# Folding the weighted rows of modulations 2 to 4 onto 64 partitions before TensorE sums them

## The chip, the cores and the metric

One Trainium2 chip, one NeuronCore. The metric is the time of one execution of the kernel on the device, in microseconds; lower is better.

## What is computed

One decoder layer on 512 tokens of width 1024, float32 throughout. It has a mixing half (sparse attention with an indexer, and retention) and a channel half (32 experts, two chosen for each token). What matters here are the six modulation rows, made from one conditioning vector c of 1024 numbers:

```python
mod = jax.nn.silu(c) @ w_ada[l] + b_ada[l]              # w_ada is 1024 x 6144
shift1, scale1, gate1, shift2, scale2, gate2 = jnp.split(mod, 6)
h = rms_norm(x, g_pre_mix) * (1.0 + scale1) + shift1
x = x + gate1 * rms_norm(mixer(h), g_post_mix)          # gate1 is modulation 2
h2 = rms_norm(x, g_pre_ffn) * (1.0 + scale2) + shift2   # shift2 is 3, scale2 is 4
x = x + gate2 * rms_norm(experts(h2), g_post_ffn)       # gate2 is modulation 5
```

## The kernel before

The kernel is written for each engine by hand. A planner (class Plan) writes one list, `steps`, and PE, DVE, ACT and POOL each walk through it, every engine doing its own part of each step, strictly in order, with semaphores between them. The list goes through the input projection in units: a unit is one block of 128 columns or rows of one of nine parts of `w_in` (qi, kw, ka, qa, va, qr, kr, vr, gr; four blocks each but for kw), eight matmuls over the contraction, each in two passes for float32. Behind each unit the list places smaller steps: two indexer scores (`idx`, L935 on PE, L1386 on ACT, L1903 and L1905 on DVE), attention steps (`pv` L990, `pt` L978, `att` L970 on PE and L1920 on DVE, `even` L1928 on DVE and L1407 on ACT), then `sums`, `even`, `keys` (top-k rounds, L1674 and L1675) and, after the last blocks of ka, va and kr, `MOD`.

Modulations 2 to 5 are made in two stages. First DVE multiplies and adds: for each half row of 512 columns (an item `("ada", i)`, i = 4 to 11, modulation m having the items 2m and 2m+1), SP loads 2 MB of `w_ada` into a place of the ring, and DVE runs eight fused multiply-adds of 128x512 (L1576) into one half of `accB`, a tile of 128 partitions by 1024. They are done in three pieces, in the `sums` steps of blocks 0 to 2 of one kind: items 4 and 5 beside qi and ka, 6 and 7 beside qa and va, 8 and 9 beside qr and kr. In the `sums` step of block 3 DVE does nothing. At the end of an item `ada_done` goes up by one. Then PE sums over the 128 partitions in `mod(m)`: two matmuls of `accB` against a matrix of ones, 512 columns each (L928, four passes), into two PSUM banks. DVE then clears `accB` (L1982) and takes the two banks into `G1`, `T2` or `S2` (L1989, L1991, L1993), and POOL loads the bias row of the next modulation into `accB`.

Walking the list, PE does the unit and the matmuls of the steps behind it and comes to `MOD` at once. DVE in the same step of the list waits for ACT's copies of the unit just done (`swap`, L1360) before it rotates it (L1660), then takes the indexer scores or the attention maxima of that step, and comes to `sums` behind those.

SP issues the loads in the order of ITEMS, each after a wait for the former user of its place. `("in", "va")`, `("in", "kr")` and `("in", "gr")` are the three loads of `w_in` behind items 6, 8 and 10. Behind the last one SP waits for `roped` and loads the retention decay into `xs[:, 2048:4096]` (L714).

Of the kernel before, what the change touches and what calls it, by code (L numbers as in the profile page):

```python
# [78 lines left out]
ALU = mybir.AluOpType  # L79
# [16 lines left out]
def last_block(kind):  # L96

    return 0 if kind == "kw" else NB - 1
# [10 lines left out]
            ("in", "va"): 3, ("ada", 7): 0, ("in", "qr"): 1, ("ada", 8): 2, ("in", "kr"): 3, ("ada", 9): 0,  # L109
            ("in", "vr"): 1, ("ada", 10): 2, ("in", "gr"): 3, ("ada", 11): 0, ("out", 0): 1, ("out", 1): 2}  # L110
FIRST_PLACES = (1, 2)


def sharing(item):

    return [other for other in ITEMS[:ITEMS.index(item) + 1] if PLACE_OF[other] == PLACE_OF[item]]


AHEAD_OF = {item: ([("first", 0)] if PLACE_OF[item] in FIRST_PLACES else [None]) + sharing(item)[:-1] for item in ITEMS}
HALVES_IN = {0: 2, 1: KD // PIECES, 2: KD // PIECES, 3: 0}  # L120
LANDED = {item: 16 * (HALVES_IN[PLACE_OF[item]] + len(sharing(item)) - (PLACE_OF[item] == 0)) for item in ITEMS}
LAST_IN = {PLACE_OF[item]: item for item in ITEMS}
ADA_BESIDE = {kind: 4 + i for i, kind in enumerate(k for k in KINDS if k != "kw")}


# [161 lines left out]
def build(nc, t, out):  # L287
# [3 lines left out]
    with ExitStack() as ctx:  # L291
        def sb(name, words, dt=F32, parts=P):
            return ctx.enter_context(nc.sbuf_tensor(name, [parts, words], dt))

        def sem(name):
            return ctx.enter_context(nc.semaphore(name))
# [6 lines left out]
        xs = sb("xs", NB * D)  # L303
# [5 lines left out]
        accB, G1, S2, T2 = (rows[:, i * D:(i + 1) * D] for i in range(4))  # L309
# [15 lines left out]
        ones = cst[:, C_ONES:C_ONES + P]  # L325
# [4 lines left out]
        va = work[:, 4096:6144].rearrange("p (b e) -> p b e", b=NB)  # L330
# [14 lines left out]
        def tail(s):  # L345
            return ring[:, s * SLOT + CHUNK:(s + 1) * SLOT]
# [3 lines left out]
        gr = tail(3).rearrange("p (b e) -> p b e", b=NB)  # L350
# [8 lines left out]
        def first_rows(half, j):  # L359

            home = (ring[:, FIRST_PLACES[j // 2] * SLOT + j % 2 * 2048:FIRST_PLACES[j // 2] * SLOT + (j % 2 + 1) * 2048]
                    if half == 0 else tail(j))
            return home.rearrange("p (k m n) -> p k m n", k=KD // PIECES, m=2)
# [39 lines left out]
        x_in, decay_in = sem("x_in"), sem("decay_in")  # L403
        cst_in, c_in, pre_in, post_in = sem("cst_in"), sem("c_in"), sem("pre_in"), sem("post_in")
        landed = [sem(f"landed{s}") for s in range(RING)]
        ada_done = sem("ada_done")
# [15 lines left out]
        mod_done, mod_ready = sem("mod_done"), sem("mod_ready")  # L422
# [65 lines left out]
        def bank(use):  # L488
            return ps[plan.bank[use]]
# [29 lines left out]
        def take(pe, use):  # L519
            for earlier in plan.before[use]:  # L520
                pe.wait_ge(*read_out(earlier))
            return ps[plan.bank[use]]

        def used_up(item):

            kind, what = item
            if kind == "first":
                return ada_done, what + 1
            if kind == "ada":
                return ada_done, what - 1  # L530
            if kind == "in":
                return unit_done, plan.unit[("unit", what, last_block(what))] + 1
            return (wout_half, 1) if what == 0 else (wout_done, NB)
# [64 lines left out]
        def land(eng, item):  # L598
            eng.wait_ge(landed[PLACE_OF[item]], LANDED[item])

        FIRST_LANDED = [first_in[0], landed[FIRST_PLACES[0]], first_in[1], landed[FIRST_PLACES[1]]] + first_in[2:6]
        FIRST_HALVES = first_in[6]

        def iT(h, j):
            at = (0, 512, 896, 1152)[j] + (h % 2) * 1280
            return retbuf[:, at:at + S - j * P]

        zero = cst[:, C_ZERO:C_ZERO + 1]
        eps = cst[:, C_EPS:C_EPS + 1]

# [66 lines left out]
        def _(sp):  # L677
# [4 lines left out]
            def first(half):  # L682
                for j in range(PIECES):
                    for r in range(KD // PIECES):
                        row = w_ada[:, j * KD // PIECES + r, 0:2 * D].rearrange("p (m n) -> p m n", m=2)
                        sp.dma_start(first_rows(half, j)[:, r, :, :], row[:, :, half * 512:(half + 1) * 512]).then_inc(  # L686
                            FIRST_LANDED[half * PIECES + j], 16)

            def first_units(half, signal):
                k = slice(half * FIRST_K, (half + 1) * FIRST_K)  # L690
                sp.dma_start(chunk(("in", "qi"))[:, k, :], w_in[:, k, COL["qi"]:COL["qi"] + 512]).then_inc(signal, 16)
                sp.dma_start(kw_chunk[:, k, :], w_in[:, k, COL["kw"]:COL["kw"] + KW]).then_inc(signal, 16)

            first(0)
            first_units(0, FIRST_HALVES)
            first(1)
            first_units(1, landed[0])
            for item in ITEMS[1:]:
                kind, what = item
                s = PLACE_OF[item]  # L700
                if AHEAD_OF[item][-1] is not None:
                    sp.wait_ge(*used_up(AHEAD_OF[item][-1]))
                if kind == "ada":
                    sp.dma_start(chunk(item), w_ada[:, :, what * 512:(what + 1) * 512]).then_inc(landed[s], 16)
                elif kind == "in":
                    sp.dma_start(chunk(item), w_in[:, :, COL[what]:COL[what] + 512]).then_inc(landed[s], 16)
                else:
                    half = slice(what * KD // 2, (what + 1) * KD // 2)
                    sp.dma_start(out_rows(what), w_out[:, half, :]).then_inc(landed[s], 16)
                if item == ("ada", 4):  # L710
                    sp.dma_start(cst[:, SOON_CONST:], t["cst"][:, SOON_CONST:]).then_inc(cst_in, 16)
                if (kind, what) == ("in", "gr"):
                    sp.wait_ge(roped, len(plan.rope))
                    sp.dma_start(xs[:, 2048:4096], t["decay"]).then_inc(decay_in, 16)  # L714
            sp.wait_ge(sc_done, plan.sc[("idx",) + IHEADS[-1]] + 1)
            sp.dma_start(w_router[:, :, 0:NG], w_grp).then_inc(router_in, 16)
            sp.dma_start(w_router[:, :, NG:NG + NE], w_exp).then_inc(router_in, 16)
            for e in (0, 3):
                sp.wait_ge(*used_up(LAST_IN[e]))
                load_gate_up(sp, e, e, gu_in[e])  # L720
# [90 lines left out]
        def _(pe):  # L811
# [87 lines left out]
            for b in range(NB):  # L899
                pe.wait_ge(x_n, b + 1)  # L900
                for k in range(FIRST_K):
                    mm = turn_in(k, b)
# [19 lines left out]
            land(pe, ("in", "qi"))  # L922

            def mod(m):
                pe.wait_ge(ada_done, 2 * m)
                for n in range(2):
                    o = take(pe, ("MOD", m, n))
                    pe.matmul(o[:, :], ones, accB[:, n * 512:(n + 1) * 512], start=True, stop=True).then_inc(mod_done, 1)  # L928
# [613 lines left out]
        def _(dve):  # L1542
            v = nc.vector
# [22 lines left out]
            def ada(i, piece, pieces):  # L1566

                m, half = i // 2, i % 2
                acc = accB[:, half * 512:(half + 1) * 512]
                w = chunk(("ada", i))  # L1570
                if piece == 0:
                    land(dve, ("ada", i))
                    if half == 0:
                        dve.wait_ge(bias_in, 16 * (m - 1))
                for k in range(piece * KD // pieces, (piece + 1) * KD // pieces):
                    ins = v.scalar_tensor_tensor(out=acc, in0=w[:, k, :], scalar=sc_[:, k:k + 1], in1=acc,  # L1576
                                                 op0=ALU.mult, op1=ALU.add)
                    if k < KD - 1:
                        link(ins)
                if piece == pieces - 1:  # L1580
                    ins.then_inc(ada_done, 1)
# [300 lines left out]
            for s in steps:  # L1882
# [13 lines left out]
                elif s[0] == "idx":  # L1896
                    b, h = s[1:]
                    i = IHEADS.index((b, h))
                    m, n = mask_of(b), (b + 1) * P
# [11 lines left out]
                elif s[0] == "att":  # L1911
                    u = s[1]
                    b, h = AHEADS[u]
                    n = (b + 1) * P
# [14 lines left out]
                elif s[0] == "sums":  # L1929
                    kind, b = s[1:]  # L1930
                    if kind == "kw":
                        dve.wait_ge(x_n, NB)
                        reduce_angles(1, posf)
                        finish_angles(1)
                    elif b < NB - 1:
                        ada(ADA_BESIDE[kind], b, NB - 1)
                elif s[0] == "keys":
                    select_keys({"qa": 4, "va": 3, "qr": 3, "kr": 2}.get(s[1], 0))
                elif s[0] == "ret":
                    h = s[1]  # L1940
                    if h == 0:
                        dve.wait_ge(decay_in, 16)
                    if h == 1:
                        dve.wait_ge(o_done, NH)
                    if h >= 2:
# [1 line left out]
                    for j in range(NB):  # L1947
                        n = S - j * P
# [3 lines left out]
                elif s[0] == "reto":  # L1952
# [8 lines left out]
                    if h == 2:  # L1961
                        for g in range(3):
                            Rg = Rsb[:, 0:NB - 1, g * RDH:(g + 1) * RDH]
                            ins = v.tensor_tensor(Rg, Rg, gr[:, 0:NB - 1, g * RDH:(g + 1) * RDH], ALU.mult)
# [13 lines left out]
                elif s[0] == "MOD":  # L1978
                    m = s[1]
# [5 lines left out]
                    for n in range(2):  # L1985
                        c = slice(n * 512, (n + 1) * 512)
                        o = bank(("MOD", m, n))
                        if m == 2:
                            ins = v.tensor_tensor(G1[:, c], o, G1[:, c], ALU.mult)  # L1989
                        elif m == 3:  # L1990
                            ins = v.tensor_copy(T2[:, c], o)  # L1991
                        elif m == 4:
                            ins = v.scalar_tensor_tensor(out=S2[:, c], in0=o, scalar=1.0, in1=S2[:, c], op0=ALU.add,  # L1993
                                                         op1=ALU.mult)
# [134 lines left out]
            for n, c in enumerate(HALVES):  # L2129
                dve.wait_ge(squared, 2 * NB + b + 1 + n)  # L2130
                ins = v.tensor_tensor(last[:, 1, c], ps[SUM_BANK[b] + n][:, :], G2[:, c], ALU.mult)
# [136 lines left out]
```

## Time and profile before

| | before |
|---|---|
| median of 3 runs | 661.7 us (658.8 to 664.02) |
| the profiled execution | 658.94 us, span 657.0 us |
| PE, matmuls | 626.6 us busy, 95% of the span |
| DVE | 374.1 us, 57% |
| ACT | 204.2 us, 31% |
| POOL | 101.3 us, 15% |
| granted TensorE clock, mean | 0.994 |
| the chain that ended last | PE 77%, DVE 8%, DMA 5%, SP's queue 5% |

"Busy" is the time in which an engine executed something; a matmul's end is modelled, so the listed length of a matmul (592 ns for a pass of 512 columns) is longer than what a pass adds to a row of them, which the chain of waits shows better. The chain of waits follows the work that ended last back from the last instruction, at each step to what released it. In the timeline a bracket shows how long the engine was idle before the instruction and who ended that.

### The profile page before, as it was taken

Reading aid. Unit: us, or ns where it says so; the run is one execution under the profiler, and the core shown is the slowest. Engines: PE = TensorE matmul, PEld = TensorE weight load, DVE = VectorE, ACT = ScalarE, POOL = GpSimd, SP = SyncE. Lnnn points to the kernel's source line nnn. Section 1 sums busy time; section 2 is a strip of 40 time slices with the busy share of each in tenths; the row PEclk is TensorE's granted clock in tenths of the full one; section 3 lists DMA queues with packets and bytes.
Section 4 is the critical chain, followed back from the end, with each engine's and each line's share of the span. In section 5 each row is a group of like instructions: output and inputs, shape, how many; then the busy total and the mean of one; then the engine's idle time right before and its main releaser. Section 6 shows DMA issues by size and latency. Waiting matters only on the chain.

```text
span 657.0 us, 7129 instructions
## 1 busy us (share of the span) xinstructions
PE 626.6 (95%) x2417; PEld 298.3 (45%) x2417; DVE 374.1 (57%) x717; ACT 204.2 (31%) x411; POOL 101.3 (15%) x96
## 2 busy tenths in 40 slices
PE   6999999999999999999999998989999999999784
PEld 4764444444444444556644564434343454433231
DVE  6848968998897753346852469743223242232045
ACT  7206434344444535421121350113122131222022
POOL 1006433300223320000000001021211212111001
PEclk9989999999999999999999999999999999999998
DMA  9996551514306080240497559599999999999997
GB/s 333 382 384 223 196 200 56 196 59 137 121 5 251 1 290 32 95 170 33 161 384 318 223 215 381 212 404 391 420 420 420 420 421 419 419 416 414 408 412 175
DMA packets 52135, 174.44 MB, mean 265 GB/s; under 512 B 9577, under 2 KB 9729, under 8 KB 41730
## 3 DMA queue, kind: packets, MB, share of 16 engines
q1 hardware_dynamic: 45024, 160.26, 62.8%
q0 software_dynamic: 6160, 12.10, 5.6%
q10 hardware_dynamic: 914, 1.61, 0.7%
q8 instruction: 20, 0.33, 0.2%
q14 instruction: 17, 0.14, 0.1%
HBM read 168.17 MB, written 15.21 MB: 279 GB/s over the span
## 4 chain that ended last, share of the span: by engine, by line
PE 77%; DVE 8%; DMA 5%; SPq 5%; issue 2%; ACT 1%; DVEq 0%; ACTq 0%
PE psum L1154 16%; PE psum L820 16%; PE psum L821 11%; PE psum L1215 9%; PE psum L1013 8%; SPq L686 2%; DMA ring<-in_w_down_exp 2%; PE psum L1124 2%; PE psum L970 2%; DMA ring<-in_w_ada 2%; PE psum L978 2%; PE psum L990 2%; DVE score L1905 1%; SPq L591 1%; PE psum L953 1%
## 5 line engine op out<-in xcount | busy, mean ns | idle before, releaser
L820 PE MATMUL psum<-hT,ring 128*128 128x512 f32 (+1 forms) x320 | 135.7, 576 | 0.1
L820 PEld LDWEIGHTS psum<-hT,ring 128*128 128x128 f32 x320 | 59.6, 190 | 68.4 <-issue 60.1
L1154 PE MATMUL psum<-ring,hT 128*64 128x512 f32 (+2 forms) x320 | 85.3, 595 | 4.2 <-DMA ring<-in_w_up_exp 3.8
L821 PE MATMUL psum<-ring,hT 128*128 128x512 f32 x192 | 85.2, 597 | 0.0
L2026 DVE TENSOR_SCALAR work<-work 128x256 f32<-128x256 f32 x16 | 4.6, 290 | 96.8 <-PE psum L1164 71.0
L1576 DVE SCALAR_TENSOR_TENSOR rows<-ring,sm,rows 128x512 f32<-128x512 f32 x64 | 55.8, 872 | 1.7
L1360 ACT ACTIVATE both_bufs<-psum 32x512 f32<-32x512 f32 (+2 forms) x68 | 38.3, 563 | 59.2 <-PE psum L820 55.7
L821 PEld LDWEIGHTS psum<-ring,hT 128*128 128x128 f32 x192 | 35.7, 190 | 44.5 <-issue 44.2
L1466 ACT ACTIVATE work<-psum 128x256 f32<-128x256 f32 x17 | 6.5, 383 | 142.8 <-PE psum L1154 142.8
L1154 PEld LDWEIGHTS psum<-ring,hT 128*64 128x64 f32 (+2 forms) x320 | 28.0, 137 | 48.2 <-issue 45.9
L1215 PE MATMUL psum<-ring,work 128*64 128x512 f32 (+1 forms) x160 | 40.1, 598 | 1.2 <-ACT work L1472 1.2
L2200 POOL DMA_INDIRECT pair_rows<-work,pid_t x16 | 16.0, 1000 | 146.9 <-DVE work L2038 146.9
L1154 PE MATMUL psum<-both_bufs,hT 128*64 128x512 f32 (+1 forms) x64 | 28.2, 593 | 2.1 <-issue 2.1
L2153 POOL TENSOR_TENSOR both_bufs<-both_bufs 128x512 f32<-128x512 f32 (+1 forms) x13 | 17.2, 1320 | 78.5 <-ACT both_bufs L1360 78.5
L2038 DVE TENSOR_SCALAR work<-psum,sinT 128x512 f32<-128x512 f32 x17 | 12.8, 751 | 28.9 <-PE psum L1215 24.4
L1154 PE MATMUL psum<-rows,hT 128*64 128x512 f32 (+1 forms) x64 | 28.1, 593 | 1.0 <-ACT hT L1459 1.0
L2028 DVE RECIPROCAL work<-work 128x256 f32<-128x256 f32 x16 | 28.1, 1753 | 0.6
L1154 PE MATMUL psum<-xs,hT 128*64 128x512 f32 x64 | 28.2, 594 | 0.0
L1013 PE MATMUL psum<-ring,hT 128*128 128x512 f32 x64 | 28.0, 593 | 0.0
L1013 PE MATMUL psum<-ring,work 128*128 128x512 f32 x64 | 28.0, 593 | 0.0
L1674 DVE MAX8 sm<-score 128x8 f32<-128x256 f32 (+2 forms) x48 | 26.7, 556 | 1.2
L1920 DVE CUSTOM_DVE_ANT_0 xs<-psum,score 128x256 f32<-128x256 f32 (+2 forms) x24 | 12.4, 554 | 24.9 <-PE psum L970 24.8
(328 smaller groups left out, 907.5 us busy)
## 6 DMA issues: line engine op xcount, KB each, us to landing
ring<-in_w_down_exp SPq DMA_DIRECT2D x20, 1024.0 KB, 21.3
ring<-in_w_ada SPq DMA_DIRECT2D x8, 2048.0 KB, 13.1
ring<-in_w_in SPq DMA_DIRECT2D x7, 2048.0 KB, 8.9
ring<-in_w_gate_exp SPq DMA_DIRECT2D x12, 1024.0 KB, 18.7
ring<-in_w_up_exp SPq DMA_DIRECT2D x12, 1024.0 KB, 22.5
ring<-in_w_ada SPq DMA_DIRECT2D x16, 512.0 KB, 10.7
ring<-in_w_gate_exp SPq DMA_DIRECT2D x16, 512.0 KB, 14.9
ring<-in_w_up_exp SPq DMA_DIRECT2D x16, 512.0 KB, 14.5
```

The lines of the kernel that those rows point to most:

```text
L686: sp.dma_start(first_rows(half, j)[:, r, :, :], row[:, :, half * 512:(half + 1) * 512]).then_inc(FIRST_LANDED[half * PIECES + j], 16)
L820: return pe.matmul(o[:, at], w[:, k, b * P:(b + 1) * P], hT3[:, k, at], **ends)
L821: return pe.matmul(o[:, :], hT3[:, k, b * P:(b + 1) * P], w[:, k, :], **ends)
L1013: mm = pe.matmul(o[:, :], mixed, w[:, k, n * 512:(n + 1) * 512], start=(half == 0 and k == 0), stop=(half == 1 and k == KD // 2 - 1))
L1154: mm = pe.matmul(o[rows, :], XT[u % 2][:, k, rows], both(GU_SLOT[place])[:, k, :, :], start=(k == 0), stop=(k == KD - 1))
L1215: mm = pe.matmul(o[rows, :], HT[u % 2][:, i, rows], down_of(DOWN_SLOT[place])[:, i, n * 512:(n + 1) * 512], start=(i == 0), stop=(i == KF ...
L1360: ins = a.activation(SWAPPED[r % 2][here, at], bank(s)[there, at], ACT.Copy)
L1576: ins = v.scalar_tensor_tensor(out=acc, in0=w[:, k, :], scalar=sc_[:, k:k + 1], in1=acc, op0=ALU.mult, op1=ALU.add)
L1674: link(v.max(top8, m))
L2028: v.reciprocal(e, e).then_inc(gu_step, 1)
L2153: g.tensor_tensor(other, other, trig[table][:, 1, at], ALU.mult).then_inc(crossed, 1)
L2200: g.indirect_dma_start(out=y_dram, out_offset=bass.IndirectOffsetOnAxis(ap=pid_t[:, u:u + 1], axis=0), in_=YO[u % 2], in_offset=None, boun ...
```

## The change

For modulations 2, 3 and 4 (FOLDED; modulation 5 stays as it was) the halves of `accB` are folded. When the second item of the modulation is done, SP issues two transfers inside SBUF: of each half, the part on the other 64 partitions is copied across, `accB[64:128, 0:512]` to partitions 0 to 63 of a new tile `OTHER_HALF` (in `xs`, where the decay comes later) and `accB[0:64, 512:1024]` to its partitions 64 to 127. In the `sums` step of block 3 of ka, va and kr, DVE waits for both transfers and adds `OTHER_HALF` to `accB`, two additions of 64x512, and raises `ada_done` once more. PE's `mod(m)` now waits for that count. It then runs four matmuls of 64 rows and 256 columns, in turn from partitions 0 to 63 and 64 to 127, into the same two banks. SP issues the transfers ahead of the loads of va, kr and gr, and holds the load of the decay until DVE's last addition is done. The counts of `ada_done` and `decay_in` are renumbered (`summed(i)`).

```diff
--- before.py
+++ after.py
@@ -109,6 +109,7 @@
             ("in", "va"): 3, ("ada", 7): 0, ("in", "qr"): 1, ("ada", 8): 2, ("in", "kr"): 3, ("ada", 9): 0,
             ("in", "vr"): 1, ("ada", 10): 2, ("in", "gr"): 3, ("ada", 11): 0, ("out", 0): 1, ("out", 1): 2}
 FIRST_PLACES = (1, 2)
+FIRST_FOLD = 2
 
 
 def sharing(item):
@@ -118,8 +119,14 @@
 
 AHEAD_OF = {item: ([("first", 0)] if PLACE_OF[item] in FIRST_PLACES else [None]) + sharing(item)[:-1] for item in ITEMS}
 HALVES_IN = {0: 2, 1: KD // PIECES, 2: KD // PIECES, 3: 0}
+def summed(i):
+
+    return i - 1 + i // 2 - FIRST_FOLD
+
+
 LANDED = {item: 16 * (HALVES_IN[PLACE_OF[item]] + len(sharing(item)) - (PLACE_OF[item] == 0)) for item in ITEMS}
 LAST_IN = {PLACE_OF[item]: item for item in ITEMS}
+FOLDED = {"ka": 2, "va": 3, "kr": 4}
 ADA_BESIDE = {kind: 4 + i for i, kind in enumerate(k for k in KINDS if k != "kw")}
 
 
@@ -527,7 +534,7 @@
             if kind == "first":
                 return ada_done, what + 1
             if kind == "ada":
-                return ada_done, what - 1
+                return ada_done, summed(what)
             if kind == "in":
                 return unit_done, plan.unit[("unit", what, last_block(what))] + 1
             return (wout_half, 1) if what == 0 else (wout_done, NB)
@@ -605,6 +612,7 @@
             at = (0, 512, 896, 1152)[j] + (h % 2) * 1280
             return retbuf[:, at:at + S - j * P]
 
+        OTHER_HALF = xs[:, 3072:3584]
         zero = cst[:, C_ZERO:C_ZERO + 1]
         eps = cst[:, C_EPS:C_EPS + 1]
 
@@ -691,6 +699,11 @@
                 sp.dma_start(chunk(("in", "qi"))[:, k, :], w_in[:, k, COL["qi"]:COL["qi"] + 512]).then_inc(signal, 16)
                 sp.dma_start(kw_chunk[:, k, :], w_in[:, k, COL["kw"]:COL["kw"] + KW]).then_inc(signal, 16)
 
+            def fold(sp, m):
+                sp.wait_ge(ada_done, summed(2 * m + 1))
+                sp.dma_start(OTHER_HALF[0:64, :], accB[64:128, 0:512]).then_inc(decay_in, 16)
+                sp.dma_start(OTHER_HALF[64:128, :], accB[0:64, 512:1024]).then_inc(decay_in, 16)
+
             first(0)
             first_units(0, FIRST_HALVES)
             first(1)
@@ -698,6 +711,8 @@
             for item in ITEMS[1:]:
                 kind, what = item
                 s = PLACE_OF[item]
+                if item in (("in", "va"), ("in", "kr"), ("in", "gr")):
+                    fold(sp, {"va": 2, "kr": 3, "gr": 4}[what])
                 if AHEAD_OF[item][-1] is not None:
                     sp.wait_ge(*used_up(AHEAD_OF[item][-1]))
                 if kind == "ada":
@@ -711,6 +726,7 @@
                     sp.dma_start(cst[:, SOON_CONST:], t["cst"][:, SOON_CONST:]).then_inc(cst_in, 16)
                 if (kind, what) == ("in", "gr"):
                     sp.wait_ge(roped, len(plan.rope))
+                    sp.wait_ge(ada_done, summed(2 * FOLDED["kr"] + 1) + 1)
                     sp.dma_start(xs[:, 2048:4096], t["decay"]).then_inc(decay_in, 16)
             sp.wait_ge(sc_done, plan.sc[("idx",) + IHEADS[-1]] + 1)
             sp.dma_start(w_router[:, :, 0:NG], w_grp).then_inc(router_in, 16)
@@ -922,7 +938,18 @@
             land(pe, ("in", "qi"))
 
             def mod(m):
-                pe.wait_ge(ada_done, 2 * m)
+                if m in FOLDED.values():
+                    pe.wait_ge(ada_done, summed(2 * m + 1) + 1)
+                    rooms = [take(pe, ("MOD", m, n)) for n in range(2)]
+                    for c in range(2):
+                        for n, o in enumerate(rooms):
+                            at, part = slice(64 * n, 64 * n + 64), slice(256 * c, 256 * c + 256)
+                            mm = pe.matmul(o[:, part], ones[at, :], accB[at, n * 512 + 256 * c:n * 512 + 256 * c + 256],
+                                           start=True, stop=True)
+                            if c == 1:
+                                mm.then_inc(mod_done, 1)
+                    return
+                pe.wait_ge(ada_done, summed(2 * m + 1))
                 for n in range(2):
                     o = take(pe, ("MOD", m, n))
                     pe.matmul(o[:, :], ones, accB[:, n * 512:(n + 1) * 512], start=True, stop=True).then_inc(mod_done, 1)
@@ -1934,12 +1961,18 @@
                         finish_angles(1)
                     elif b < NB - 1:
                         ada(ADA_BESIDE[kind], b, NB - 1)
+                    elif kind in FOLDED:
+                        dve.wait_ge(decay_in, 32 * (FOLDED[kind] - FIRST_FOLD + 1))
+                        for n in range(2):
+                            at, part = slice(64 * n, 64 * n + 64), accB[64 * n:64 * n + 64, n * 512:n * 512 + 512]
+                            ins = v.tensor_tensor(part, part, OTHER_HALF[at, :], ALU.add)
+                        ins.then_inc(ada_done, 1)
                 elif s[0] == "keys":
                     select_keys({"qa": 4, "va": 3, "qr": 3, "kr": 2}.get(s[1], 0))
                 elif s[0] == "ret":
                     h = s[1]
                     if h == 0:
-                        dve.wait_ge(decay_in, 16)
+                        dve.wait_ge(decay_in, 32 * len(FOLDED) + 16)
                     if h == 1:
                         dve.wait_ge(o_done, NH)
                     if h >= 2:
```

## Rows read from the trace of the kernel before

**Rows 1.** The page: busy time, share of the span and instructions of each engine.

```profile
PE 626.6 (95%) x2417; PEld 298.3 (45%) x2417; DVE 374.1 (57%) x717; ACT 204.2 (31%) x411; POOL 101.3 (15%) x96
```

**Rows 2.** Chain of waits around modulation 2: start us, length us, what.

```profile
88.29 0.63 PE psum L935 x4
88.92 1.91 PE psum L928 x4
90.83 6.88 PE psum L820 x16
...
100.15 0.69 DVE work L1660
```

**Rows 3.** Timeline around modulation 2: start, length, engine, line, [idle <-releaser].

```profile
86.15 2.33 DVE L1576 SCALAR_TENSOR_TENSOR rows<-ring,sm,rows 128x512 f32<-128x512 f32 x3
...
88.32 0.37 SPq L706 DMA_DIRECT2D ring<-in_w_in  x1
...
91.35 2.46 DVE L1905 SCALAR_TENSOR_TENSOR score<-both_bufs,sm,score 128x256 f32<-128x256 f32 x2
...
94.09 0.91 DVE L1982 MEMSET rows<- 128x1024 f32 x1 [0.28 <-DVE score L1905]
...
100.15 0.69 DVE L1660 TENSOR_TENSOR work<-psum,both_bufs 128x512 f32<-128x512 f32 x1 [4.02 <-ACT both_bufs L1360]
```

**Rows 4.** Chain of waits where the DVE stretch ends.

```profile
137.82 0.50 ACT xs L1407
...
138.45 0.31 PE psum L978
```

**Rows 5.** Timeline around modulation 3.

```profile
151.34 2.32 DVE L1576 SCALAR_TENSOR_TENSOR rows<-ring,sm,rows 128x512 f32<-128x512 f32 x3
...
160.19 0.08 DVE L1920 DVE_READ_ACCUMULATOR2_ANT sm<- 128x1 f32 x1
...
161.01 0.17 DVE L1928 RECIPROCAL sm<-sm 128x2 f32<-128x2 f32 x1 [0.73 <-ACT xs L1396]
```

**Rows 6.** Chain of waits around and behind modulation 3.

```profile
159.12 1.92 PE psum L928 x4
...
169.80 1.18 PE psum L970 x4
170.99 7.06 PE psum L820 x16
```

**Rows 7.** Timeline around modulation 4.

```profile
226.28 2.67 DVE L1576 SCALAR_TENSOR_TENSOR rows<-ring,sm,rows 128x512 f32<-128x512 f32 x3
...
235.80 0.08 DVE L1920 DVE_READ_ACCUMULATOR2_ANT sm<- 128x1 f32 x1
```

**Rows 8.** Chain of waits at modulation 4.

```profile
234.81 1.91 PE psum L928 x4
```

**Rows 9.** Chain of waits, an indexer pair of 64 rows by 512 columns.

```profile
146.63 1.06 PE psum L935 x4
```

**Rows 10.** Instructions of line 2007: durations in ns min/median/max.

```profile
L2007 DVE TENSOR_TENSOR xs<-xs,work x4: 1225/1225/1226, 357.8 to 389.1; 128x1024 f32<-128x1024 f32 x4
```

**Rows 11.** DMA issues: engine, count, KB each, median us to landing.

```profile
ring<-in_w_in SPq DMA_DIRECT2D x7, 2048.0 KB, 8.9
...
cst<-in_cst SPq DMA_DIRECT2D x1, 131.0 KB, 2.3
```

**Rows 12.** Windows, PE alone: stretch, us, PE busy (x), granted clock, DMA share, GB/s.

```profile
41.00:42.00 1.00, 1.00 (x3) 0.61 1.06 385
...
43.00:44.00 1.00, 1.00 (x6) 0.50 1.04 382
...
648.00:649.00 1.00, 0.14 (x1) 1.00 1.09 188
...
652.00:653.00 1.00, 0.00 (x0) 0.60 1.09 217
```

**Rows 13.** Windows, all engines: stretch, us, busy of PE, PEld, DVE, ACT, POOL, clock.

```profile
408.00:412.00 4.00, 1.65 (x10) 0.97 (x8) 3.45 (x22) 0.66 (x2) 0.00 (x0) 1.00 0.48 186
```

## The prediction

> **What bounds the kernel now.** I read the page's busy times first, then the chain of waits in order of time, and then the timeline around the three places that the change touches. PE is busy for 95% of the span [rows 1], so each microsecond that PE loses counts unless it falls into a stretch where PE waits for another engine anyway. There is one such stretch near the change: the chain runs on PE up to 97.7 us, passes over ACT to DVE's rotation at 100.15 us [rows 2], and stays on DVE, one DVE instruction behind the other, until ACT and PE take it back at 137.8 and 138.45 us [rows 4]. Before and behind that it is PE's again: through modulation 3 at 159.12 us and modulation 4 at 234.81 us [rows 6, 8].
>
> The reader should see who stands at the head of that DVE stretch. The rotation at 100.15 us came after DVE had been idle for 4.02 us, and ACT's copies of PE's last unit ended the wait [rows 3]. So the stretch starts when PE has finished the unit behind modulation 2, and a late PE moves all of it.
>
> **The product, removed and added.** Now four passes of 512 columns cost 1.91 us, and the sixteen passes of the unit behind cost 6.88 us [rows 2], or 0.43 us a pass. The new product is eight passes of 256 columns, each worth 0.215 us by its columns. Whether two of 64 rows run side by side can be read from the indexer: its two heads lie on partitions 0 to 63 and 64 to 127, and their four passes of 512 columns cost 1.06 us [rows 9] where 4 x 0.43 = 1.71 us would be due one after the other. So they do run side by side, at 2 x 0.43 us plus 0.2 us. The new product holds the same work, 4 x 0.215 us + 0.2 = 1.06 us. But a unit behind 64-row products costs 7.06 us instead of 6.88 [rows 2, 6]. The gain per modulation is (1.91 + 6.88) - (1.06 + 7.06) = 0.67 us, for three 2.0 us. The bounds: 1.9 us each if everything of the old cost vanished, and -0.2 us if the passes went one after another (8 x 0.215 + 0.2 = 1.92, then 7.06). I take 0.67, since the indexer is the same shape of work.
>
> **The additions.** SBUF plus SBUF, 128x1024, takes 1.225 us [rows 10]; two of 512 columns by half the partitions I price at the same 1.22 us in all, as DVE's time goes by columns. The lower bound, if half the partitions halved it, is 0.6 us.
>
> **The transfers.** Two of 128 KB each, inside SBUF. No row shows one. Item 5 is done at 86.15 + 2.33 = 88.48 us [rows 3], SP is free then (it issued va's load at 88.32 us, behind which nothing was under way), so both are issued by about 89.3 us. The nearest row is a load of 131 KB that landed in 2.3 us; the far bound is a 2 MB load at 8.9 us [rows 11]. DVE comes to the addition only at 93.8 us (91.35 + 2.46) [rows 3]. With 2.3 us they land at 91.6 us, 2 us before they are needed, so I cost them at nothing; with 8.9 us they would land at 98.2 us and cost 4.4 us. For modulations 3 and 4 the items are done at 153.66 and 228.95 us and DVE comes at 160.27 and 235.88 us [rows 5, 7], 6.6 and 6.9 us later, so the cover is larger. The Trainium skill, DMA: Bandwidth & Descriptors, puts the fixed part of any transfer at about 2.0 us; by that figure alone, as an estimate, they would land near 91.3 us plus their bytes, and the sum would be the same as by the row. va's load and item 7's move back by about 1 us, past two issues; both are used two projection kinds later, after more than 30 us. The decay's load moves back by under 1 us and is used when all units but gr's are done.
>
> **The wait that is added.** This is the large term. PE's `mod(m)` used to wait for DVE's item, done one unit earlier. It now waits for an addition that stands behind everything that DVE does in the same step, and that work starts from PE's own last matmuls. PE is ready at the head of L928; behind it on PE is the whole rest of the list.
>
> Modulation 2: PE is ready at 88.92 us [rows 2]. ACT copies the unit, DVE rotates it and takes two indexer scores until 93.81 us, where the clearing now follows [rows 3]. The additions end at 93.84 + 1.22 = 95.06 us, and PE can start at about 95.15 us: a stall of 6.2 us. Less the 0.67 us: +5.55 us on PE. DVE clears and takes the banks behind that and is still done 4 us before the next rotation, which waits for PE's unit and ACT. So the delay passes whole into the DVE stretch, and through it to 138.45 us.
>
> Modulation 3: PE is ready at 159.12 us [rows 6]. DVE ends the maxima at 160.27 us [rows 5], adds until 161.5 us; PE starts at 161.6 us. Stall 2.5 us, less 0.67: +1.8 us. The additions lie partly in DVE's idle 0.73 us before the reciprocal [rows 5], which moves by 0.5 us and is still ahead of PE. PE, ACT and PE again carry the chain behind it [rows 6], so it counts whole.
>
> Modulation 4: PE ready at 234.81 us [rows 8], DVE done with the maxima at 235.88 us [rows 7], additions to 237.1 us, PE at 237.2 us. Stall 2.4 us, less 0.67: +1.7 us.
>
> **The clock.** PE stands still for 6.2 us at modulation 2. The granted clock was full in the microsecond of the last matmul (648 to 649) and fell during 652 to 653 us, some 4 us after it [rows 12]. A pause of 2.1 us inside 408 to 412 us, where PE was busy for 1.65 us, left it full [rows 13]. So I expect it to fall to 1.2 GHz in the long stall and not in the two short ones. What it costs is read at 41 to 44 us, where PE worked on at the lower level for about 3 us [rows 12], losing half of that, 1.5 us; I take 1.6 us. Bounds 0 and 3 us.
> The Trainium skill, TensorE: Matmul & The Clock Gate, Part 1, has the throttled clock as the default which activity releases. By that rule applied to every stall the two short ones would be followed by slow passes as well; that is a rival below, priced from rows 12.
>
> **Sum.** +5.55 + 1.6 + 1.8 + 1.7 = +10.65 us. The profiled execution took 658.94 us, so this would be 669.6 us in its terms. The median of the runs is 661.7 us, 2.8 us above it; with the same 10.65 us that gives 672.3 us, and I forecast 672 us, as the median is what will be measured.
>
> **The rivals.** "Within 1%" means within about 6.6 us of 661.7, which is about what a measurement of this kernel can tell from no change.
>
> 1. The stall at modulation 2 does not cost the clock (the fall comes late or is over before PE resumes): +9.05 us, 670.7 us. For it: one tail is thin evidence on when it falls. Chance 0.17.
> 2. The clock falls in all three stalls, or stays low longer: another 1.6 us each, 675.5 us. For it: at 41 us it fell although PE was listed as busy [rows 12]. Against it: the 2.1 us pause. Chance 0.13.
> 3. The transfers land late, as 2 MB loads do: +4.4 us at modulation 2, about 2 us more at modulation 3, so 676 to 678 us. Against it: the queue is empty when they are issued. Chance 0.07.
> 4. Part of the stall is absorbed, at the DVE stretch or behind modulations 3 and 4, or the additions cost half: about +5 us, 667 us. Against it: DVE is idle for 4.02 us at the head of the stretch, waiting for PE. Chance 0.10.
> 5. Not slower: the additions are ready before PE comes. The place is the `sums` step on DVE; it decides from the point where DVE ends its addition by 88.92, 159.12 and 234.81 us, which is 6.2, 2.5 and 2.4 us earlier than worked out. Then only the 2.0 us of the product remain: 659.7 us. Against it stands DVE's strict order. Chance 0.05.
> 6. The change does not do what it says, the passes running one after another: +2.6 us on the forecast, 675 us, and inside the range; chance 0.05.
>
> My forecast has 0.43.
>
> **How the numbers follow.** Cases 1, 2, 3, 6 and the forecast are all slower by over 1%, together 0.85; case 4 lies about the bound of 668.3 us and case 5 inside it, 0.12 within 1%; a gain of over 1% would take more than the whole product is worth, so of the 0.15 of cases 4 and 5 only 0.03 is put there, for what I have not seen. The range from 666 to 677 us holds the forecast, cases 1, 2, 4, 6 and the nearer half of 3, and leaves out 5.
>
> **What the profile after would show.** The new products: chain entries near 1.1 us (1.9 or more would contradict). PE idle before each, with DVE's addition as releaser, for 6.2, 2.5 and 2.4 us. The granted clock below 1 in the few microseconds behind modulation 2 only. The rotation that stood at 100.15 us at about 107.3 us. DVE not waiting for the transfers. I am wrong if PE finds the additions done, if the DVE stretch starts nowhere near 107 us, or if DVE stands idle before the additions on a transfer.

## The result, and the profile after

| | before | after |
|---|---|---|
| median of 6 runs | 659.62 us (656.74 to 664.02) | 675.25 us (673.5 to 676.89) |
| ratio of the two | | 1.0236 (1.0214 to 1.0258) |
| the profiled execution | 658.94 us, span 657.0 us | 675.96 us, span 674.1 us |
| granted TensorE clock, mean | 0.994 | 0.979 |

The change costs 15.6 us. 672 us had been forecast, +10.65 us; the measured time lies inside the range from 666 to 677 us, at the figure that rival 2 had been given. The forecast had been added to 661.7 us, the median of three runs. The median of six is 659.62 us, so the absolute time comes out about 2 us nearer to the forecast than the change does.

The page of the kernel after, busy time as in [rows 1]. PE executes twelve passes more and is busy for 5.8 us more, though each sum has less work in it:

```profile
PE 632.4 (94%) x2429; PEld 300.8 (45%) x2429; DVE 378.6 (56%) x723; ACT 204.4 (30%) x411; POOL 101.6 (15%) x96
```

The timeline around modulation 2, the counterpart of [rows 3]. L704 and L705 are the transfers, L1968 the additions, L947 the new product, L836 the unit behind it, L1687 the rotation:

```profile
86.88 0.54 SPq L704 DMA_DIRECT2D xs<-rows  x1
87.46 0.60 SPq L705 DMA_DIRECT2D xs<-rows  x1
...
89.73 2.45 DVE L1932 SCALAR_TENSOR_TENSOR score<-both_bufs,sm,score 128x256 f32<-128x256 f32 x2
...
92.22 1.39 DVE L1968 TENSOR_TENSOR rows<-rows,xs 64x512 f32<-64x512 f32 x2
93.66 2.08 PE L947 MATMUL psum<-rows,cst 64*128 64x256 f32 x8 [6.36 <-DVE rows L1968]
...
107.11 0.69 DVE L1687 TENSOR_TENSOR work<-psum,both_bufs 128x512 f32<-128x512 f32 x1 [8.83 <-ACT both_bufs L1387]
```

PE stands still for 6.36 us, released by the additions, which follow the indexer scores without a gap. The rotation that heads the DVE stretch comes at 107.11 us. The DMA issues list the transfers; with 2.3 us to landing they are there at about 90.4 us, before DVE asks:

```profile
xs<-rows SPq DMA_DIRECT2D x6, 128.0 KB, 2.3
```

The timeline at modulations 3 and 4, for [rows 5, 7]:

```profile
167.19 1.38 DVE L1968 TENSOR_TENSOR rows<-rows,xs 64x512 f32<-64x512 f32 x2
...
168.62 2.08 PE L947 MATMUL psum<-rows,cst 64*128 64x256 f32 x8 [2.51 <-DVE rows L1968]
```

```profile
246.87 1.26 POOL L2189 TENSOR_TENSOR ring<-ring,both_bufs 128x512 f32<-128x512 f32 x1
...
247.59 1.79 DVE L1968 TENSOR_TENSOR rows<-rows,xs 64x512 f32<-64x512 f32 x2
...
249.44 1.93 PE L947 MATMUL psum<-rows,cst 64*128 64x256 f32 x8 [2.83 <-DVE rows L1968]
```

The chain of waits, product and unit behind it at the three places, for [rows 2, 6, 8]. The unit was 6.88 us long before:

```profile
93.66 2.08 PE psum L947 x8
95.73 8.94 PE psum L836 x16
...
168.62 2.08 PE psum L947 x8
170.70 9.00 PE psum L836 x16
...
249.44 1.93 PE psum L947 x8
251.37 7.91 PE psum L837 x16
```

Nothing in a unit has changed; it is the clock. Windows of PE alone, columns as in [rows 12], where the granted clock falls and where it returns (0.50 is 1.2 GHz, 1.00 is 2.4 GHz; a value between them is a microsecond with both):

```profile
88.00:89.00 1.00, 0.00 (x0) 1.00 0.85 195
89.00:90.00 1.00, 0.00 (x0) 0.60 0.90 145
...
98.00:99.00 1.00, 1.00 (x2) 0.50 1.04 385
99.00:100.00 1.00, 1.00 (x3) 0.78 1.06 391
```

```profile
167.00:168.00 1.00, 0.00 (x0) 0.85 1.04 350
168.00:169.00 1.00, 0.38 (x2) 0.50 1.03 377
...
174.00:175.00 1.00, 1.00 (x3) 0.73 1.05 395
```

```profile
249.00:250.00 1.00, 0.56 (x4) 0.81 1.02 391
250.00:251.00 1.00, 1.00 (x8) 0.50 1.07 418
...
253.00:254.00 1.00, 1.00 (x4) 0.98 0.95 395
```

It fell to 1.2 GHz at all three places, not at the first alone, and stayed there while PE was at work again. The Trainium skill, TensorE: Matmul & The Clock Gate, Part 1, names the throttled clock as the default that activity releases; the trace agrees with the direction of it, with the low stretches standing behind PE's pauses of 6.36, 2.51 and 2.83 us.

Not every pause of this length is followed by a fall. Later in the layer PE waits for a load of weights, 2.56 us in the kernel before and 2.96 us in the kernel after, and the granted clock stays full through both. The pause before, and then the windows of before and after:

```profile
613.09 3.64 PE L1154 MATMUL psum<-ring,hT 128*32 128x512 f32 x32 [2.56 <-DMA ring<-in_w_up_exp]
```

```profile
610.00:620.00 10.00, 7.44 (x42) 1.00 1.03 406
```

```profile
626.00:636.00 10.00, 7.04 (x41) 1.00 1.03 408
```

Where the time went, from the rows above and those of before:

| us | modulation 2 | 3 | 4 | all |
|---|---|---|---|---|
| PE's wait for the additions | 6.36 | 2.51 | 2.83 | 11.7 |
| clock: product and unit above 1.06 + 7.06 | 2.90 | 2.96 | 1.72 | 7.6 |
| gain of the product as forecast | -0.67 | -0.67 | -0.67 | -2.0 |
| sum | 8.6 | 4.8 | 3.9 | 17.3 |

The two profiled executions differ by 17.0 us, the medians by 15.6 us; single executions of one kernel lie several microseconds apart (656.74 to 664.02 us before). These two differ elsewhere too, by amounts that nearly cancel. The one of before lost 1.7 us to the low clock at 41 to 44 us [rows 12], which the one of after did not. The one of after had to wait longer for a later transfer, seen in the chain of waits, first before and then after:

```profile
404.84 5.70 DMA work<-h_rows,tok_t
```

```profile
420.55 7.43 DMA work<-h_rows,tok_t
```

### The profile page after: what moved, and what is told of

Its sections match the earlier page's. It is cut to its first block, busy times and chain, and to the rows that moved or that the text cites. A ratio compares the mean times of both kernels' runs of the same rounds, so it can differ in the third digit from the quotient of the medians.

```text
span 674.1 us, 7166 instructions
## 1 busy us (share of the span) xinstructions
PE 632.4 (94%) x2429; PEld 300.8 (45%) x2429; DVE 378.6 (56%) x723; ACT 204.4 (30%) x411; POOL 101.6 (15%) x96
## 4 chain that ended last, share of the span: by engine, by line
PE 72%; DVE 10%; SPq 9%; DMA 5%; issue 2%; ACT 2%; DVEq 0%; ACTq 0%
PE psum L836 16%; PE psum L1181 14%; PE psum L837 11%; PE psum L1040 8%; PE psum L1242 7%; SPq L588 4%; DMA ring<-in_w_down_exp 2%; SPq L694 2%; DVE score L1932 2%; PE psum L1151 2%; DMA ring<-in_w_ada 2%; PE psum L997 2%; PE psum L1005 2%; PE psum L1017 2%; SPq L598 1%
## 5 line engine op out<-in xcount | busy, mean ns | idle before, releaser
L836 PE MATMUL psum<-hT,ring 128*128 128x512 f32 (+1 forms) x320 | 139.6, 589 | 0.1
L836 PEld LDWEIGHTS psum<-hT,ring 128*128 128x128 f32 x320 | 60.8, 195 | 71.1 <-issue 62.7
## 6 DMA issues: line engine op xcount, KB each, us to landing
ring<-in_w_ada SPq DMA_DIRECT2D x16, 512.0 KB, 10.7
```

The costliest lines, as they stand in the source:

```text
L836: return pe.matmul(o[:, at], w[:, k, b * P:(b + 1) * P], hT3[:, k, at], **ends)
```

## The experiments

Each run is compared with the kernel before on its own chip. Four questions: is it the product, the wait, or the clock; do the transfers matter; does the order help; what does the clock answer to.

**The product alone.** The kernel before, with the new product in the place of the old one for modulations 2 to 4. There is no transfer and no addition, so half of each sum is left out. The edit, shortened where dots stand:

```diff
                 pe.wait_ge(ada_done, 2 * m)
+                if m < 5:
+                    rooms = [take(pe, ("MOD", m, n)) for n in range(2)]
+                    for c in range(2):
+                        for n, o in enumerate(rooms):
+                            ...
+                            mm = pe.matmul(o[:, part], ones[at, :], ...)
+                            ...
+                    return
                 for n in range(2):
```

> The kernel before with only the new product: eight passes of 64 rows and 256 columns for modulations 2 to 4, no transfer, no addition, no new wait; half of each sum over the partitions is left out. It prices the product alone. Theory (passes run side by side): 1.06 us a product against 1.91, the unit behind 7.06 against 6.88, so -0.67 us each and -2.0 us in all, ratio 0.997, clock full. Rival (passes one after another): +0.5 us in all, ratio 1.001. Rival (64-row products make the clock fall): +5 us or more, clock below 1 behind them.

Measured 657.01 us against 658.32, ratio 0.9981 (0.9967 to 0.9996), which is -1.3 us. The chain of waits there, the three products and the unit behind the last:

```profile
88.32 0.86 PE psum L931 x8
...
157.94 1.14 PE psum L931 x8
...
233.81 1.13 PE psum L931 x8
234.94 7.06 PE psum L821 x16
```

Eight passes of 256 columns in 0.86 to 1.14 us: they run side by side, and the granted clock was full at all three places. Both rivals fall. The interval reaches from -0.3 to -2.2 us, so the times alone do not exclude the 2.0 us that were forecast; the traces put the gain at 1.0 us. It is smaller because both PSUM banks are now taken before the first pass, where the old product used the first while the second was still being read. At modulation 4 PE waited for DVE's read of that bank (0.7 us) and at 3 for ACT's (0.3 us); from the steps ahead to the end of the unit the three places gained 0.85 and 0.3 us and lost 0.2 us.

**The wait alone.** The changed kernel with the old product; DVE's sums go to the spare tile:

```diff
-                            ins = v.tensor_tensor(part, part, OTHER_HALF[at, :], ALU.add)
+                            ins = v.tensor_tensor(OTHER_HALF[at, :], part, OTHER_HALF[at, :], ALU.add)
```

The rest of the edit, not shown, makes `mod(m)` wait for the additions and then run the old two matmuls.

> The changed kernel with the old product: the transfers, the additions (their result goes to the spare tile) and PE's wait are kept, and PE sums all 128 partitions of the unfolded rows by the old four passes. Theory (the loss is the wait and the clock behind it, whatever product stands there): at least as slow as the changed kernel, by 2 us more when the old product is priced at the full clock and by up to 4 at the lower one: +17.6 to +19.6 us on the kernel before, ratio 1.027 to 1.030, with the clock falling at all three places. Rival (64-row products make the clock fall): full clock, waits alone, +11.6 us, ratio 1.018.

Measured 676.21 us against 658.32, ratio 1.0266 (1.0238 to 1.0295), +17.9 us. So no 64-row product is needed for the loss. In its chain of waits the four old passes at the first two places, with the units behind:

```profile
95.38 3.78 PE psum L947 x4
99.16 7.52 PE psum L836 x16
...
170.62 2.47 PE psum L947 x4
173.09 8.09 PE psum L836 x16
```

Together 11.3 and 10.6 us where 8.8 us were taken before [rows 2, 6]: the clock fell here too.

**PE kept at work in the wait.** The changed kernel with products of the identity matrix while DVE adds:

```diff
                 if m in FOLDED.values():
+                    rooms = [take(pe, ("MOD", m, n)) for n in range(2)]
+                    pe.wait_ge(cst_in, 32)
+                    stream(rooms[0], {2: 7, 3: 3, 4: 3}[m])
                     pe.wait_ge(ada_done, summed(2 * m + 1) + 1)
-                    rooms = [take(pe, ("MOD", m, n)) for n in range(2)]
```

> The changed kernel, with 7, 3 and 3 idle products of 512 columns on PE (about 0.86 us each) in the waits of modulations 2, 3 and 4, so that PE works while DVE adds. Theory (waits of 6.4, 2.5 and 2.8 us, and the clock fall that PE's rest brings about): the waits keep their length, the clock stays at its upper level and the units behind fall back to 7.06 us, so about 7.6 us come back from the changed kernel: +9.6 us on the kernel before, ratio 1.015. Rival (the 64-row products themselves make the clock fall): the fall stays, ratio 1.024 as for the changed kernel.

Measured 669.05 us against 658.32, ratio 1.0164 (1.0138 to 1.0189), +10.7 us: about 5 us less than the changed kernel with the same wait. The timeline of PE and its windows:

```profile
87.16 6.28 PE L1027 MATMUL psum<-cst 128*128 128x512 f32 x14
93.60 1.13 PE L949 MATMUL psum<-rows,cst 64*128 64x256 f32 x8 [0.16 <-DVE rows L1970]
```

```profile
86.00:106.00 20.00, 19.84 (x57) 1.00 0.65 224
164.00:178.00 14.00, 13.89 (x46) 1.00 0.69 254
244.00:256.00 12.00, 12.00 (x49) 1.00 0.89 339
```

The product stands at 93.60 us, as in the changed kernel, but the clock is full: this separates the two losses. Less than 7.6 us came back because the three idle products ran over the wait by about 0.5 and 0.7 us at modulations 3 and 4; 6.4 + 3.0 + 3.5 us of waiting less the 2.0 us make the 10.9 us that fit what was measured.

**Part of the filling.** The same with 5, 1 and 1 products.

> As the run whose waits were filled with idle products, but with 5, 1 and 1 of them, so that PE rests about 2.0, 1.6 and 1.9 us in place of 6.4, 2.5 and 2.8. The waits of PE for DVE's additions stay as long as in the changed kernel. Theory (what costs the clock is the length of PE's rest, not the wait): pauses this short leave the clock up, as the pause of 2.1 us in the kernel before did, ratio as with full filling, 1.016. Rival (any pause of that kind can meet a fall, by when in time it comes): the clock falls at one or more of the three places, 1.7 to 3 us each, ratio 1.019 to 1.024.

Measured 669.96 us against 658.64, ratio 1.0182 (1.0145 to 1.0219). The interval holds the full filling's 1.0164 and also a part of the rival's 1.019 to 1.024, so the time does not decide between them. The profile speaks for the theory, in the one execution that it shows. Its timeline has the pauses that were left:

```profile
93.75 1.14 PE L949 MATMUL psum<-rows,cst 64*128 64x256 f32 x8 [1.87 <-DVE rows L1970]
...
165.90 1.13 PE L949 MATMUL psum<-rows,cst 64*128 64x256 f32 x8 [1.20 <-DVE rows L1970]
...
243.85 1.13 PE L949 MATMUL psum<-rows,cst 64*128 64x256 f32 x8 [1.05 <-DVE rows L1970]
```

The granted clock was full behind all three. So pauses of 1.05 to 1.87 us cost nothing here. At the same three places the profiles of the changed kernel, of the wait alone and of the run without transfers (below) show nine pauses of 2.5 us or more and nine falls, and the run with the early additions (below) adds a tenth. The length alone does not decide it, though: 2.56 and 2.96 us elsewhere left the clock full, as shown above. The clock also falls without a long pause. In the kernel after it was at the lower level from 420.3 to 423.7 us, as it was before at 41 to 44 us, and PE had last paused for 0.94 and 0.19 us there. Both times PE had just run sixteen passes of one or two columns; that these brought the fall about is not shown.

**No transfers.** The changed kernel without L704 and L705; DVE adds each part to itself, so the sums come out wrong.

> The changed kernel without the two transfers and without DVE's wait for them; DVE adds each half row's own part to itself, so half of the sum is left out and the rest counted twice. SP's wait for the item stays. Theory (the transfers land before DVE comes): the same time as the changed kernel, ratio 1.024. Rival (DVE or the loads behind them suffer from the transfers): lower, by up to 4.4 us, 1.017.

Measured 676.25 us against 658.36, ratio 1.0264 (1.0245 to 1.0284). Nothing is won, so nothing hung on the transfers. Its ratio stands 0.3% above the changed kernel's, but the two intervals overlap. Its products and units add up to 2.8, 2.9 and 1.7 us above 8.12 us (1.06 + 7.06), as in the kernel after, so at the three places nothing differs.

**The additions early.** DVE's additions at the head of block 3's step, ahead of rotation, scores and attention:

```diff
             for s in steps:
+                if s[0] == "unit" and s[1] in FOLDED and s[2] == NB - 1:
+                    add_halves(s[1])
                 if s in plan.rope:
                     rotate(s)
```

`add_halves`, not shown, holds the two additions and their wait for the transfers; they are gone from the `sums` step.

> The changed kernel, with DVE's two additions moved to the head of the step of block 3 (ahead of the rotation and the indexer scores). Theory (the length of the wait is set by what DVE does ahead of the additions): modulations 3 and 4 have their sums ready at about the time PE comes (under 0.5 us of waiting), modulation 2 waits about 3.8 us for the transfers and the additions; the clock falls once at most. Sum: 3.8 - 2.0 + 1.7 to 3 = about +4 us on the kernel before, ratio 1.006. Rival (the transfers, not the order of DVE's work, set the wait): the waits stay as long as they are, ratio 1.024.

Measured 665.55 us against 658.32, ratio 1.0112 (1.0086 to 1.0138), +7.2 us (5.7 to 9.1) in place of 4. The timeline at modulation 2:

```profile
90.66 1.26 POOL L2189 TENSOR_TENSOR both_bufs<-both_bufs 128x512 f32<-128x512 f32 x1 [5.02 <-ACT both_bufs L1387]
91.22 1.95 DVE L1913 TENSOR_TENSOR rows<-rows,xs 64x512 f32<-64x512 f32 x2 [2.94 <-DMA xs<-rows]
...
93.22 2.08 PE L947 MATMUL psum<-rows,cst 64*128 64x256 f32 x8 [4.50 <-DVE rows L1913]
```

The order of DVE's work set the wait: at modulations 3 and 4 it is gone but for the waits for a bank. At 2 it shrinks to 4.50 us, not 3.8: now DVE does wait for the transfers (2.94 us), and the additions take 1.95 us. And 4.50 us is still enough for the clock: the unit behind took 9.02 us. The wait of 4.50 us and 2.98 us of slow passes, less the 1.3 us that the product was worth alone, make 6.2 us, which is inside the interval. Here the transfers are on the path; in the change as made they are not.

**The product late.** PE's product moved into the unit behind it, behind 7, 4 and 4 of its eight matmuls:

```diff
                 for k in range(KD):
+                    if (name, b) in LATER and k == LATER[name, b][1]:
+                        mod(LATER[name, b][0])
```

`LATER` names the units and the counts; the `MOD` step of PE is empty now.

> The changed kernel, with PE's product moved into the unit behind it: it stands behind 7, 4 and 4 of that unit's eight matmuls (about 6.0, 3.4 and 3.4 us of work) for modulations 2, 3 and 4. Transfers and additions stay where they are. Theory (the loss is the wait of PE and the clock that falls in it): PE finds the additions done, the clock stays up, and only the gain of the product is left, which the run with the product alone measured at 0.2%: ratio 0.997 to 0.999. Rival (additions and transfers cost DVE time that reaches the end by another way): ratio 1.003 or more, with DVE late at the rotation behind modulation 2.

Measured 658.28 us against 658.36, ratio 1.0001 (0.9985 to 1.0016). All 15.6 us are gone, by moving PE's wait behind work that it has anyway. In the chain of waits around modulation 3 the unit stands in two parts about the product, with no pause:

```profile
159.29 3.63 PE psum L837 x8
162.92 1.06 PE psum L950 x8
163.98 3.65 PE psum L837 x8
```

That is 8.34 us, where 8.80 us were taken before [rows 2, 6]. A gain of 0.46 us at two places is too small for this comparison to show.

**The late product without the fold.** The kernel before, its old product behind four matmuls of the next unit.

> The kernel before, its product of 128 rows unchanged but moved behind 4 of the 8 matmuls of the next unit for modulations 2 to 4; no folding. It is the control for the late product. Theory (the move alone is worth nothing, PE waited for almost nothing there; the fold is worth the difference to the run with the late folded product): ratio 1.000. Rival (the move itself gains, by hiding the short waits for PSUM banks): 0.998 or lower.

Measured 659.0 us against 658.36, ratio 1.0015 (0.9997 to 1.0033): the move alone wins nothing. Here the same stretch is 3.63 + 1.72 + 3.45 = 8.80 us.

```profile
158.98 3.63 PE psum L821 x8
162.61 1.72 PE psum L931 x4
164.33 3.45 PE psum L821 x8
```

**Both, early additions and late product**, behind 5, 1 and 1 matmuls.

> The additions at the head of block 3's step, as in the run with the early additions, and the product behind 5, 1 and 1 matmuls of the next unit. Theory: as the run with the late product alone, ratio 0.997 to 0.999, if the early additions do not make DVE late at modulation 2, where they put it about 2.5 us behind (the transfers land after ACT's copies are done): then up to 1.003.

Measured 657.77 us against 658.36, ratio 0.9987 (0.9973 to 1.0000), on one chip with the two runs above. It has the lowest median of the versions that compute the whole layer, and is clearly faster than the change as made. It can't be told from the late product alone, and against the kernel before its interval just reaches 1. The DVE stretch was not late: its rotation stood at 99.62 us, 10.9 us behind the end of the indexer pair, where before it took 11.2 us [rows 2].

## Why the prediction was right, and where it was off

- What bounds, and who stands at the head of the DVE stretch: held. The whole delay passed through the stretch: the rotation and the PE step that ends it both came 7.0 us later, at 107.11 and 145.42 us for 100.15 and 138.45 us [rows 2, 4]. That the rotation stood so near to the forecast 107.3 us is luck. PE had come to the product 1.6 us earlier than before (87.3 us for 88.92), since the low clock of 41 to 44 us was missing. Measured from there the delay was 8.6 us, where 7.15 us had been worked out.
- The wait as the large term: held. 6.36, 2.51 and 2.83 us against 6.2, 2.5 and 2.4. The run with the wait alone and the one with the late product show that it is the cause, from both sides.
- The additions: 1.39 and 1.38 us for 1.22, and 1.79 us at modulation 4, which makes most of that place's 0.4 us.
- The transfers at nothing: held, 2.3 us to landing as in the row taken, and the run without them was no faster.
- The product at -0.67 us each: it runs side by side as read from the indexer. When it stands alone the gain is 1.3 us in all for 2.0, with an interval that still reaches 2.0; its traces show about 1.0, because the early taking of the second bank was left out of the sum.
- The clock: this step failed. I expected the fall "in the long stall and not in the two short ones", 1.6 us in all. It fell in all three and cost 2.9, 3.0 and 1.7 us, 7.6 us. Both halves of the step were weak. Whether short pauses count was read from one pause of 2.1 us [rows 13]. The same trace has one of 2.56 us that left the clock full as well, and yet the clock fell behind the 2.51 us at modulation 3. So no rule by length can be read from these pauses, neither that short ones are free nor that all of them cost. What a fall costs was read from one stretch of 3 us [rows 12], where behind the long stall PE worked at the lower level for about 6 us. Rival 2 had this mechanism, at a chance of 0.13; the evidence was evenly thin for both, and it deserved more. That its 675.5 us meets the measured 675.25 us is partly luck: it stands for +13.85 us where 15.6 us were measured, and the higher median under it makes up the difference.
- Rival 3 was priced too low. By the rows that gave 4.4 us at modulation 2, loads of 8.9 us would also have cost about 3.1 us at modulation 3 and 2.8 us at modulation 4, which is some 683 us and outside the range. The transfers took 2.3 us, so nothing hung on it.
- The sum was 10.65 us and the medians say 15.6. The missing 6.0 us of the clock and the 0.6 us of the waits overshoot that by 1.7 us, less than single executions of one kernel differ among themselves.

## What to carry to other kernels

Before halving an engine's work, look for what its new input stands behind on the other engines: 0.67 us of product was bought with a wait for work that starts only when PE itself is done. Where such a wait can't be avoided, place it behind work that the waiting engine already has; here that gave back everything. And price a pause of TensorE twice, once for its length and once for the slow passes that can follow it. The second price is a risk and not a certainty, so it belongs in the range.

## What the runs showed of the hardware

- At the three places the granted clock fell behind all ten pauses of 2.5 to 6.4 us, in four kernels. It fell 1.5 to 5.2 us after PE's last pass, and three times only when PE had started again (in the kernel after between 249 and 250 us, PE's start being at 249.44 us). Each fall cost 1.5 to 3.0 us of slow passes. Three pauses of 1.05 to 1.87 us there cost none.
- Pauses of 2.56 and 2.96 us elsewhere left the clock full, and it fell at 41.2 us before and at 420.3 us after with no pause of 1 us ahead.
- Two additions of 64x512 took 1.38 us, where one of 128x1024 took 1.225 us [rows 10]: half the partitions saved DVE nothing.
- The same two took 1.79 us at modulation 4 and 1.95 us in the run with the early additions, where a POOL addition on SBUF ran across the first of them. That POOL slows DVE there is what the timeline suggests; it was not tested by itself.
- A unit of 128-row products took 7.06 us behind products of 64 rows and 6.88 us behind products of 128: the switch seems to cost PE about 0.2 us.
